# Kernel study: GpSimd multiplies two row tiles by the shift in one instruction

## The edit

Two row tiles are multiplied in one instruction, with the shift given as a second tensor operand that is repeated over the 256 columns (a step of zero) instead of a scalar. The pairs are added as pairs (128 x 512), and one addition of 128 x 256 at the end brings the two halves together. A drain stands in front of each multiplication too. The scratch `m.pw` grows from 3 to 4 rows of 256 and begins 1 KB earlier. For each seam, 8 multiplications and 7 additions of 128 x 256 become 4 multiplications and 3 additions of 128 x 512 and 1 addition of 128 x 256.

```
-    m.pw = at("pw", o + 2 * K, [3, COLS])
+    m.pw = at("pw", o + K, [2, 2, COLS])
...
         pool.wait_ge(s.full[0], 16 * (self.u // 2 + 1))
-        for k in range(KD):
-            w = m.wraw[:, 0, self.base + k * COLS:self.base + (k + 1) * COLS]
-            nc.gpsimd.tensor_scalar(m.pw[:, k % 2] if k else m.pw[:, 2], w, self.shift(k), None, ALU.mult)
+        raw = m.wraw[:, 0, self.at].rearrange("p (k c) -> p k c", c=COLS)
+        for k in range(0, KD, 2):
+            shifts = self.shift(slice(k, k + 2)).unsqueeze(2).to_broadcast([P, 2, COLS])
+            pool.drain()
+            nc.gpsimd.tensor_tensor(m.pw[:, 1 if k else 0], raw[:, k:k + 2], shifts, ALU.mult)
             pool.drain()
             if k:
-                one = nc.gpsimd.tensor_tensor(m.pw[:, 2], m.pw[:, 2], m.pw[:, k % 2], ALU.add)
-        one.then_inc(s.pw, 1)
+                nc.gpsimd.tensor_tensor(m.pw[:, 0], m.pw[:, 0], m.pw[:, 1], ALU.add)
+        pool.drain()
+        nc.gpsimd.tensor_tensor(m.pw[:, 0, 0], m.pw[:, 0, 0], m.pw[:, 0, 1], ALU.add).then_inc(s.pw, 1)
...
-            mm = nc.tensor.matmul(m.bank[6][:, 8 + j:9 + j], m.pw[:, 2, j * P:(j + 1) * P], m.one, start=True, stop=True)
+            mm = nc.tensor.matmul(m.bank[6][:, 8 + j:9 + j], m.pw[:, 0, 0, j * P:(j + 1) * P], m.one, start=True, stop=True)
...
     def shift(self, chunk):
-        return lambda k: self.m.mod[:, chunk * KD + k:chunk * KD + k + 1]
+        all_tiles = self.m.mod[:, chunk * KD:(chunk + 1) * KD]
+        return lambda k: all_tiles[:, k if isinstance(k, slice) else slice(k, k + 1)]
```

## What the kernel has to compute

```
def modulate(h, shift, scale):
    return h * (1 + scale[:, None, :]) + shift[:, None, :]

h = modulate(rms_norm(x, norm_ffn2[l]), sh3, sc3)
x = x + 0.5 * g3[:, None, :] * swiglu(h, ffn2_w_in[l], ffn2_w_out[l])
```

## The kernel as it stood

| | |
|---|---|
| median of three executions | 2840.02 us (2839.91 to 2840.32) |
| the profiled execution's own time | 2841.29 us |
| its span in the profile | 2839.6 us |
| busy: TensorE / VectorE / ScalarE / GpSimd | 2814.9 / 1593.5 / 882.2 / 261.4 us |
| `pool_shift`, 40 multiplications (L616) | 56.6 us busy |
| `pool_shift`, 35 additions (L619) | 34.5 us busy |

### Its profile

The page is one execution under the profiler, slowest core; times in us unless marked ns, Lnnn a source line. Parts: engine busy times, 40 slices in busy tenths (PEclk is TensorE's granted clock), DMA queues, the critical chain, the costliest instruction groups (busy, mean ns, idle before and its releaser), DMA issues.

```text
span 2839.6 us, 34836 instructions
## 1 busy us (share of the span) xinstructions
PE 2814.9 (99%) x13308; PEld 2311.1 (81%) x13308; DVE 1593.5 (56%) x2298; ACT 882.2 (31%) x1052; POOL 261.4 (9%) x164
## 2 busy tenths in 40 slices
PE   7999999999999999999999999999999999999999
PEld 6888877878888888888787888888888888788887
DVE  7554578886533565356787762364433457743332
ACT  3221243452222322123435321243212346532121
POOL 0000034520000200002273000000000001100000
PEclk9999999999999999999999999999999999999999
DMA  6643533225423255253321562222323321223231
GB/s 263 210 163 133 185 125 98 71 90 200 184 74 114 93 178 204 102 204 136 102 71 60 192 217 82 105 101 88 106 87 103 111 99 46 76 102 118 74 110 68
DMA packets 64781, 351.18 MB, mean 124 GB/s; under 512 B 7844, under 2 KB 10276, under 8 KB 38312
## 3 DMA queue, kind: packets, MB, share of 16 engines
q1 hardware_dynamic: 63592, 347.91, 34.5%
q10 hardware_dynamic: 1088, 1.97, 0.4%
HBM read 345.78 MB, written 2.10 MB: 123 GB/s over the span
## 4 chain that ended last, share of the span: by engine, by line
PE 94%; DVE 4%; ACT 1%; DVEq 0%; issue 0%; DMA 0%; SPq 0%; ACTq 0%
PE bank L357 30%; PE bank L359 30%; PE bank L358 30%; PE bank L365 1%; PE bank L1407 1%; PE bank L1383 1%; DVE m_mod_big L2547 1%; DVE m_acc L478 0%; DVE m_hL L542 0%; DVE m_t L535 0%; DVE m_x L1233 0%; DVE m_wL L303 0%; DMA m_mod_big<-in_ada_w 0%; ACT m_sq L469 0%; ACT m_wH L310 0%
## 5 line engine op out<-in xcount | busy, mean ns | idle before, releaser
L357 PE MATMUL bank<-m_hH,m_wH 128*128 128x512 f32 x2464 | 968.5, 393 | 8.4 <-DVE m_wL L303 7.2
L359 PE MATMUL bank<-m_hH,m_wL 128*128 128x512 f32 x2464 | 960.3, 390 | 0.0
L358 PE MATMUL bank<-m_hL,m_wH 128*128 128x512 f32 x2464 | 960.0, 390 | 0.0
L303 DVE TENSOR_TENSOR m_wL<-m_wraw,m_wH 128x2048 fp32r<-128x2048 f32 (+3 forms) x199 | 486.8, 2446 | 545.5 <-ACT m_wH L310 545.3
L310 ACT ACTIVATE m_wH<-m_wraw 128x2048 fp32r<-128x2048 f32 (+3 forms) x231 | 450.5, 1950 | 920.5 <-PE bank L359 898.1
L357 PEld LDWEIGHTS bank<-m_hH,m_wH 128*128 128x128 f32 x2464 | 463.6, 188 | 109.9 <-issue 10.7
L359 PEld LDWEIGHTS bank<-m_hH,m_wL 128*128 128x128 f32 x2464 | 463.1, 188 | 96.8
L358 PEld LDWEIGHTS bank<-m_hL,m_wH 128*128 128x128 f32 x2464 | 463.5, 188 | 93.4
L357 PE MATMUL bank<-m_guH,m_wH 128*128 128x512 f32 x1248 | 489.4, 392 | 0.4 <-DVE m_guL L1560 0.4
L359 PE MATMUL bank<-m_guH,m_wL 128*128 128x512 f32 x1248 | 485.8, 389 | 0.0
L358 PE MATMUL bank<-m_guL,m_wH 128*128 128x512 f32 x1248 | 485.8, 389 | 0.0
(11 more groups left out here) (314 smaller groups left out, 1943.1 us busy)
## 6 DMA issues: line engine op xcount, KB each, us to landing
m_wraw<-in_ffn_in SPq DMA_DIRECT2D x132, 1024.0 KB, 4.8
m_mod_w<-in_ada_w SPq DMA_DIRECT2D x144, 512.0 KB, 4.6
m_wraw<-in_ffn_out_a SPq DMA_DIRECT2D x24, 1536.0 KB, 8.4
m_wraw<-in_ffn_out_b SPq DMA_DIRECT2D x24, 1280.0 KB, 5.5
m_wraw<-in_mix SPq DMA_DIRECT2D x30, 1024.0 KB, 4.8
m_wraw<-in_mix SPq DMA_DIRECT2D x26, 512.0 KB, 3.6
m_mod_big<-in_ada_w SPq DMA_DIRECT2D x16, 512.0 KB, 11.5
m_x<-in_x SPq DMA_DIRECT2D x2, 1024.0 KB, 6.4
```

Of the source, the lines that this page charges most:

```text
L303: nc.vector.tensor_tensor(m.wL[:, j, 0:size], m.wraw[:, j, 0:size], f(m.wH[:, j, 0:size]), ALU.subtract).then_inc(s.low, 1)
L357: nc.tensor.matmul(out, a[0], b[0], start=first, stop=False)
L358: nc.tensor.matmul(out, a[0], b[1], start=False, stop=False)
L359: return nc.tensor.matmul(out, a[1], b[0], start=False, stop=last)
```

## A guess before measuring

TensorE, busy for 99% of the span, was taken to bound the kernel. Chain delays of 4.45 and 3.1 us plus clock 0.8 + 0.8 - 1.7 gave +7.45 us: median 2847.4 us, range 2840.0 to 2852.0.

## On the chip

Change in run time: +0.26%.

The changed kernel takes **2846.8 us** (median of 10 executions, 2845.65 to 2849.4), the kernel before 2839.91 beside it (10 executions, 2839.32 to 2840.42). The ratio is 1.0026, with a 95% interval of 1.0018 to 1.0034: **6.9 us slower**. The prediction was 2847.4 (2840.0 to 2852.0), on the side of slower. The profiled execution of the changed kernel took 2846.28 us, its span is 2844.5.

A forecast was written before the change was run, and what follows sets the result against it.

The forecast's parts named there:

- The bound and the places: Whole kernel: only TensorE's delays count; three seams hide all holds (0 us), the two into ffn2 hide nothing.
- GpSimd, waiting, goes first: Seams: a GpSimd instruction held up by VectorE runs before VectorE's next; that L607 took 1.22 us instead of 0.74.
- rival 1: Seams: VectorE keeps its place before waiting GpSimd, so the kernel is not slower, 2840.0 to 2841.0 us; chance 22%.
- The price of a multiplication: GpSimd in the seams: a 128x512 multiplication with the repeated operand takes 1.30 us, bounds 0.93 and 2.6.
- rival 3: GpSimd in the seams: the zero step is slow, 2.6 us per multiplication, giving 2857.9 us; chance 10%.
- The wait for L662: Both seams into ffn2: TensorE waits about 3 us for this instruction (L659 in the old numbering).
- The second seam: Second seam into ffn2: the last L478 ends at 1562.3, 3.1 us after L339 began before.
- Rival 2: Seams: the zero step reads almost nothing, the second seam's 1.5 us and clock return, about 2837.6 us; chance 8%.
- TensorE's clock: Both seams into ffn2: slower clock after waits costs 0.8 us each (0 to 1.7), less 1.7 the second already pays.
- The sum: Both seams into ffn2 together: 4.45 + 0.8 + 3.1 + 0.8 - 1.7 = 7.45 us slower.
- `pool_shift`: GpSimd's share in a seam: over in 13 to 16 us instead of 20, worth nothing in itself.

The follow-up runs named there:

- e1: The changed kernel with the old pool_shift in the two seams into ffn2 alone, the new one in the other three: 2839.32 us.
- e2: The changed kernel with the new pool_shift in the two seams into ffn2 alone, the old one in the other three: 2847.68 us.
- e12: The changed kernel, unaltered, profiled a second time: 2847.24 us.
- e11: The kernel before, unaltered, profiled a second time: 2840.16 us.
- e4: Against the kernel before, GpSimd's share left out: pool_shift only fills its result with zeros and reads nothing; 2837.83 us.
- e5: Against the kernel before, the width alone: scalar multiplications kept, their products added as pairs of 128x512; 2843.64 us.
- e8: The changed kernel with GpSimd starting six tiles later in the two seams into ffn2: 2843.0 us.
- the two single edits: Against the kernel before, one run with the repeated operand alone (2845.43 us) and one with the width alone (2843.64 us).
- e10: Against the kernel before, GpSimd makes only the eight scalar multiplications, the additions left out: 2838.22 us.

## Afterwards

### Why the prediction was right, step by step

- **The bound and the places: right.** Nothing waits for the share; three seams hide their holds (e1), two pass them on whole (e2).
- **GpSimd, waiting, goes first: right,** so rival 1 fell. The L607 of 607.25 took 1.78. Rival 1 asked that fewer than half of VectorE's instructions behind a long piece pay over 0.5 us. In the first seam five of seven do, by 0.65 to 1.09 us; the other two pay 0.38 (L607) and 0.17 (L303).
- **The price of a multiplication: mis-sized.** The prediction named a multiplication well off 1.3 us as a sign of being wrong, and this one came. I took 1.30 us from the row of 128x512; beside nothing it takes 1.04 in the seam at 947 us of the changed kernel:

```profile
952.08 1.04 POOL L618 TENSOR_TENSOR m_pw<-m_wraw,m_mod 128x512 f32<-128x512 f32 x1 [0.21 <-issue]
953.26 1.29 POOL L621 TENSOR_TENSOR m_pw<-m_pw 128x512 f32<-128x512 f32 x1
```

  So a multiplication with an operand of step zero is a little cheaper than one with two full operands (1.04 against the 1.30 of the earlier trace rows), rival 3 fell, and the first seam's chain grew by 21.25 - 17.74 = 3.51 us instead of 4.45. The wait for L662 was 2.0 (2.5 in e12) instead of 3. From the zero of the seam L662 ends after 17.02 us in both (616.92 - 599.90 and 1560.76 - 1543.74); predicted were 18.0 (617.3 - 599.27) and 18.3 (1558.1 - 1539.84).
- **The second seam: the step that failed.** "3.1 us after L339 began before (1559.21, already 1.5 late)" took one profile's stall for the kernel's. Against the chain of 17.74 that e11 shows, the growth is 3.5 us, as in the first seam; against the profiled 19.32 it would be 1.93. For the same reason the kernel had no 1.7 us of clock to give back; in the profile with the stall it was 0.9 (share less chain 12.07 us, against 11.14 in its first seam). Rival 2 rested on the same row and fell with it.
- **TensorE's clock: within the bounds, uneven, charged too high on the whole.** The forecast charged 0.8 us for each seam and called 0 to 1.7 possible. In the changed kernel's profile the clock fell in the first seam alone, where L478 was still awaited (0.81 and 0.50 from 616 to 620, then 0.84), and cost nothing: share and chain grew by the same. In e12 it fell in both seams (0.51 and 0.63 from 618 to 622; 0.74, 0.50 and 0.91 from 1566 to 1572), and the second's share was 33.57 with a chain of 21.26, 1.2 us more than the 32.38 above. Here is the slowest stretch of each, the first seam of the changed kernel and the second of e12:

```profile
618.00:620.00 2.00, 2.00 (x7) 1.51 (x6) 1.89 (x4) 1.22 (x3) 0.00 (x0) 0.50 0.35 82
```

```profile
1568.00:1570.00 2.00, 2.00 (x6) 1.61 (x7) 1.30 (x6) 0.78 (x2) 0.00 (x0) 0.50 0.12 45
```

  The same form in e2 lost 0.9 and 1.0. So over these six seams the clock cost 0 to 1.2 us, 0.5 on average. The executions of the changed kernel spread from 2845.65 to 2849.4, those of the kernel before over 1.1 us beside it, but over 3.2 us (2838.7 to 2841.93) and 3.5 (2838.89 to 2842.35) in the larger groups beside e1 to e4 and e5 to e8. What makes either spread is not shown: the chain and the clock within a seam were recorded for the profiled executions alone. What there is speaks for the clock in e5: its four executions with a mean granted clock of 0.996 are its four slowest (2844.36 to 2845.98), the other seven, at 0.997 and 0.998, took 2842.91 to 2844.32. In the changed kernel's ten the two don't go together so.
- **The sum.** Predicted was +7.45 us on the profiled execution's 2841.29; the changed kernel's profiled execution took 2846.28, which is +5.0, and its seams' shares give 3.51 + 0.99 (32.38 - 31.39) = 4.5 of that. The sum was thus 2.5 too high: 0.94 of chain and 0.8 of clock in the first seam and 1.2 in the second (2.2 against 0.99), less about 0.4 by which the two executions differ in the rest of the program. In return the profile of before stood 1.27 over its median, and that of the changed kernel 0.5 under its own, 1.8 together, which leaves the forecast 0.6 us too high. The closeness is luck in part: errors cancelled. By typical seams it is plainer: the first was charged 5.25 us and cost 3.5, the second 2.2 and cost 3.5. The sum that holds is 3.5 + 3.5 = 7.0, with 6.9 measured.
- **`pool_shift`** is over in 14.2 us, within the 13 to 16 predicted; as predicted, it helps nobody.

What stays open: when exactly the clock falls, which differs between executions of one kernel, what spreads the executions, and why the chains of the two single edits come to 3.9 and 4.6 us in a seam against 3.5 for both. The meetings differ in each kernel, and no run here separates the part that chance has in them.

### What to carry to other kernels

Before making a helper engine's work "bigger and fewer", ask what each instruction holds while it runs, and whom: the gain of 5 us on GpSimd was of no use to anyone, and the holds went in full into a chain of VectorE that had no slack. Keep scalar operands on GpSimd where VectorE's two-input instructions run beside it and have no slack: turning a scalar into a repeated tensor cost 5.9 us by itself here, though each multiplication became shorter (0.93 to 0.61 us). And take a second profile of the kernel before ahead of any sum that leans on one stall in it: the one here was of that execution.

### What the runs showed of the hardware

- GpSimd's tensor_scalar of 128x256 is held up by VectorE's two-input instructions (2.92 us beside one, 0.93 free) but hardly holds them (at most 0.22 us in e10's first seam): eight cost VectorE's chain 0.41 us, while eight tensor_tensor of the same size with the shift repeated (1.06 us with their own holds, 0.61 free) took it 2.0 to 2.65 us further.
- A tensor operand with a step of zero made the 128x512 multiplication 1.04 us, against 1.30 for two full operands. For 128x256 it took 0.61 us, and the multiplication by a scalar 0.93.
- A VectorE instruction of 128x4 was held like a large one: 1.23 us instead of 0.16 behind a GpSimd addition of 1.29 (e8), which is 1.07 of hold against the 1.12 of an L478 of 128x512 (e5).
- Of a GpSimd tensor_tensor and a two-input VectorE instruction issued 0.02 to 0.06 us apart, the first went first (before, e11 and e5), and this decided 1.6 us of a seam.
